# Two-map attention on eight cores: the score matmuls of both maps issued in turn, each in its half of the array's rows

### What does this kernel compute?

```python
SEQ = 2048; DEPTH = 2; HEAD_DIM = 64; DA_HEADS = 4; Q_BLOCK = 128
...
    def block(i):
        q0 = i * Q_BLOCK
        qb = lax.dynamic_slice_in_dim(q, q0, Q_BLOCK, axis=1).astype(jnp.float32)
        s = jnp.einsum('bqhmd,bkhmd->bhmqk', qb, kf) * scale
        rel = (q0 + jnp.arange(Q_BLOCK))[:, None] - k_idx[None, :]
        bias = jnp.moveaxis(table[t5_bucket(rel)][..., :DA_HEADS], -1, 0)
        s = jnp.where(rel >= 0, s + bias[None, :, None], NEG)
        pm = jax.nn.softmax(s, axis=-1)
        w = pm[:, :, 0] - lam * pm[:, :, 1]
        return jnp.einsum('bhqk,bkhe->bqhe', w.astype(v.dtype), v)
```

### What was edited?

For "a", the call for a piece of map 0 now issues the matmuls of both maps, and the call for map 1 returns at once. The order is, for each half of 512 columns, map 0 and then map 1, and after all of them the bias matmuls of map 0 and then of map 1, where the diagonal is near. Before the first of them TensorE waits until both pairs of banks are free. Projections that stood between the two pieces now follow both. VectorE's, ScalarE's and the DMA programs stay as they are, and so does the work of "b" and "c".

```diff
@@ -728,9 +728,12 @@
             m, c0, w = pieces(JOBS[n])[p]
             pair = 2 * (piece_no[0] % 2)
             piece_no[0] += 1
-            if pair in pair_free:
-                fs, fk = pair_free[pair]
-                pe.wait_ge(fs.h, fs.at(*fk))
+            if st == "a" and m == 1:
+                return
+            for b in ((pair, (pair + 2) % 4) if st == "a" else (pair,)):
+                if b in pair_free:
+                    fs, fk = pair_free[b]
+                    pe.wait_ge(fs.h, fs.at(*fk))
             if st == "c":
                 kvh, g = hd // 4, hd % 4
                 for half in range(2):
@@ -750,22 +753,40 @@
                 pair_free[pair] = (s_P, (l, n))
                 return
             i = tile_of(st, s)
-            p0, K = (m * 64, 64) if st == "a" else (0, 96)
-            q = qr[hd % 2][p0:p0 + K, i * 128:(i + 1) * 128]
+            if st == "a":
+                last = (w - 1) // 512
+                for half in range(last + 1):
+                    a = c0 + 512 * half
+                    b = min(a + 512, c0 + w)
+                    for mp in range(2):
+                        mm = pe.matmul(PS((pair + 2 * mp) % 4 + half)[:, 0:b - a], qr[hd % 2][mp * 64:mp * 64 + 64, i * 128:(i + 1) * 128],
+                                       kr[hd % 2][mp * 64:mp * 64 + 64, a:b], start=True, stop=True)
+                        if half == last and c0 + w <= (i - 1) * 128:
+                            mm.then_inc(s_S.h, s_S.mark(l, n, p + mp))
+                if c0 + w > (i - 1) * 128:
+                    for mp in range(2):
+                        for half in range(last + 1):
+                            a = c0 + 512 * half
+                            b = min(a + 512, c0 + w)
+                            near = max(a, (i - 1) * 128)
+                            if near < b:
+                                for part in range(2):
+                                    mm = pe.matmul(PS((pair + 2 * mp) % 4 + half)[:, near - a:b - a], ident, bA[:, part, hd, near - (i - 1) * 128:b - (i - 1) * 128],
+                                                   start=False, stop=True, skip_group_check=True)
+                        mm.then_inc(s_S.h, s_S.mark(l, n, p + mp))
+                for mp in range(2):
+                    pair_free[(pair + 2 * mp) % 4] = (s_T, (l, n, p + mp))
+                return
+            q = qr[hd % 2][0:96, i * 128:(i + 1) * 128]
             for half in range((w + 511) // 512):
                 a = c0 + 512 * half
                 b = min(a + 512, c0 + w)
                 ps = PS(pair + half)
-                near = max(a, (i - 1) * 128 if st == "a" else i * 128)
-                mm = pe.matmul(ps[:, 0:b - a], q, kr[hd % 2][p0:p0 + K, a:b], start=True, stop=True)
+                near = max(a, i * 128)
+                mm = pe.matmul(ps[:, 0:b - a], q, kr[hd % 2][0:96, a:b], start=True, stop=True)
                 if near < b:
-                    if st == "a":
-                        for part in range(2):
-                            mm = pe.matmul(ps[:, near - a:b - a], ident, bA[:, part, hd, near - (i - 1) * 128:b - (i - 1) * 128],
-                                           start=False, stop=True, skip_group_check=True)
-                    else:
-                        mm = pe.matmul(ps[:, near - a:b - a], ident, maskB[:, near - i * 128:b - i * 128],
-                                       start=False, stop=True, skip_group_check=True)
+                    mm = pe.matmul(ps[:, near - a:b - a], ident, maskB[:, near - i * 128:b - i * 128],
+                                   start=False, stop=True, skip_group_check=True)
             mm.then_inc(s_S.h, s_S.mark(l, n, p))
             pair_free[pair] = (s_T, (l, n, p))
```

### What did one profiled run look like?

The page is one execution under the profiler, slowest core; times in us unless marked ns, Lnnn a source line. Parts: engine busy times, 40 slices in busy tenths (PEclk is TensorE's granted clock), DMA queues, the critical chain, the costliest instruction groups (busy, mean ns, idle before and its releaser), DMA issues.

```text
span 2644.4 us, 50788 instructions; the slowest of 8 cores (2608.2 to 2644.4 us)
## 1 busy us (share of the span) xinstructions
PE 2196.8 (83%) x15114; PEld 1154.5 (44%) x15114; DVE 1343.8 (51%) x3010; ACT 1350.3 (51%) x2942; POOL 1081.3 (41%) x1930
## 2 busy tenths in 40 slices
PE   0699998867769879998877999977777787999898
PEld 0245555535446334443333555545445532444343
DVE  2334666556764552223562566664777356222255
ACT  3145776667766632222443567665777565222243
POOL 3114544445244014553671545435444510455343
PEclk9877998878789889999998999877978898999999
DMA  9735888678997965672864687885998696477244
GB/s 215 112 61 95 142 129 131 122 129 147 172 154 102 160 100 52 69 76 82 176 174 68 95 133 125 139 147 98 148 169 149 128 154 125 37 77 80 63 139 141
DMA packets 970948, 318.52 MB, mean 120 GB/s; under 512 B 925580, under 2 KB 954680, under 8 KB 970296
## 3 DMA queue, kind: packets, MB, share of 16 engines
q1 hardware_dynamic: 828432, 264.52, 52.3%
q0 software_dynamic: 140672, 49.16, 18.3%
q10 hardware_dynamic: 1576, 1.59, 0.3%
HBM read 137.81 MB, written 25.18 MB: 62 GB/s over the span
## 4 chain that ended last, share of the span: by engine, by line
PE 59%; SPq 11%; issue 7%; DMA 7%; DVE 6%; POOL 6%; ACT 4%; POOLq 0%; DVEq 0%; ACTq 0%
PE ps L596 13%; PE ps L670 7%; PE ps L603 6%; SPq L1618 6%; DMA arena<-arena 6%; PE ps L760 6%; PE ps L791 5%; PE ps L683 4%; PE ps L642 3%; PE ps L615 3%; DVE arena L1072 3%; PE ps L764 3%; PE ps L676 2%; PE ps L739 2%; PE ps L690 2%
## 5 line engine op out<-in xcount | busy, mean ns | idle before, releaser
L1072 DVE TENSOR_SCALAR_CACHE_REDUCE arena<-ps 128x1024 f32<-128x1024 f32 (+7 forms) x512 | 497.6, 988 | 441.5 <-PE ps L764 224.0
L760 PE MATMUL ps<-arena 96*128 96x512 bf16 (+7 forms) x1280 | 395.6, 385 | 140.0 <-DVE arena L1072 134.1
L924 ACT ACTIVATE arena<-arena 128x1152 bf16<-128x1152 f32 (+15 forms) x256 | 306.3, 1197 | 146.8 <-DMA arena<-arena 84.9
L596 PE MATMUL ps<-arena 128*128 128x512 bf16 x1536 | 366.4, 382 | 14.7 <-SPq L568 14.7
L918 ACT ACTIVATE arena<-arena 128x1152 bf16<-128x1152 f32 (+15 forms) x256 | 306.0, 1197 | 107.9 <-DVE arena L1072 103.1
L1251 DVE SCALAR_TENSOR_TENSOR arena<-arena,ps 128x512 f32<-128x512 f32 x192 | 131.9, 687 | 385.0 <-ACT arena L975 381.9
L975 ACT ACTIVATE arena<-ps 128x512 f32<-128x512 f32 x192 | 114.7, 597 | 415.7 <-PE ps L603 415.7
L1072 DVE TENSOR_SCALAR_CACHE_REDUCE arena<-ps,arena 128x128 f32<-128x128 f32 (+7 forms) x256 | 208.1, 816 | 139.2 <-PE ps L764 65.5
L1400 POOL TENSOR_TENSOR arena<-arena 128x512 f32<-128x512 f32 x96 | 121.9, 1270 | 318.2 <-ACT arena L863 318.1
L596 PEld LDWEIGHTS ps<-arena 128*128 128x128 bf16 x1536 | 150.9, 98 | 198.1 <-issue 19.1
L683 PE MATMUL ps<-arena 128*128 128x256 bf16 x1536 | 201.4, 290 | 43.2 <-DMA arena<-w_in 22.2
(11 more groups left out here) (186 smaller groups left out, 3622.8 us busy)
## 6 DMA issues: line engine op xcount, KB each, us to landing
arena<-w_in POOLq DMA_DIRECT2D x68, 256.0 KB, 7.2
arena<-x SPq DMA_DIRECT2D x32, 512.0 KB, 10.7
arena<-arena SPq DMA_TRANSPOSE x716, 3.7
x_scr<-arena SPq DMA_DIRECT2D x16, 512.0 KB, 3.1
arena<-x_scr SPq DMA_DIRECT2D x16, 512.0 KB, 4.3
out<-arena SPq DMA_DIRECT2D x16, 512.0 KB, 3.1
u_scr<-arena SPq DMA_DIRECT2D x14, 512.0 KB, 3.7
arena<-u_scr SPq DMA_DIRECT2D x14, 512.0 KB, 7.4
```

The lines of the kernel that those rows point to most:

```text
L596: pe.matmul(PS(pg), WG[wb][:, kc, br, :], hT[:, kc, tb * 512:(tb + 1) * 512], start=kc == 0, stop=kc == 7)
L760: mm = pe.matmul(ps[:, 0:b - a], q, kr[hd % 2][p0:p0 + K, a:b], start=True, stop=True)
L924: act.activation(out=PB[slot4(n)][:, 0:N], in_=SB[s_slots(n)[0]][:, 0:N], func=AF.Exp, scale=-1.0, bias=mn[:, 4 * (n % 4) + last:4 * (n % ...
L1072: dve.tensor_scalar(out=buf[:, c0:c0 + w], in0=PSP((pair + 2 * p) % 4)[:, 0:w], scalar1=0.0, scalar2=start, op0=ALU.add, op1=ALU.min, accu ...
```

### How long did it take before?

| | |
|---|---|
| time, median of 3 runs | 2632.37 us (2628.42 to 2633.44) |
| time of the profiled execution | 2646.02 us |
| its span, the slowest of 8 cores | 2644.4 us (others from 2608.2) |
| TensorE matmul busy | 2196.8 us (83%) |
| VectorE busy | 1343.8 us (51%) |
| ScalarE busy | 1350.3 us (51%) |
| GpSimd busy | 1081.3 us (41%) |
| TensorE's share of the chain that ended last | 59% |
| granted TensorE clock, mean of each core | 0.904 to 0.919 |
| L760, score matmuls of "a" and "b" | 395.6 us busy, x1280; 140.0 us idle before |
| L1072, VectorE reads of 1,024 columns (+7 forms) | 497.6 us busy, x512; 441.5 us idle before |

### What was predicted before the run?

TensorE was taken to set the pace in the first mixer, except in each layer's last head. Of 54 us of overlap 41 would stay, less 16 us of waiting: 25 us gained, 2,607 us, range 2,585 to 2,632.

### Did it help?

New time over old: 0.9914, so faster.

| | before | after |
|---|---|---|
| median | 2632.33 us (4 runs) | 2610.22 us (4 runs) |
| range of the runs compared | 2628.42 to 2633.44 | 2605.30 to 2612.43 |
| ratio after / before, 95% interval | | 0.9914 (0.9897 to 0.9931) |
| span of the profiled execution, slowest core | 2644.4 | 2610.8 |

The kernel got faster, by 22.1 us between the medians and by 0.86% in the ratio.

What follows compares the result with a forecast made beforehand.

Steps and rivals of the forecast that it cites:

- The cause: First mixer: both maps' score matmuls overlap when nothing stands between them; two of 512 columns take 0.60 us, four 0.61.
- The first term: First mixer's pairs of pieces, 24 a head: overlap wins 6.8 us a head, 54 us over four heads and two layers.
- The second term: First mixer's 64 long jobs: waiting until both maps' banks are free costs 0.25 us more each, 16 us.
- The third step: First mixer: the three heads that TensorE bounds keep some 41 of the 54 us; the last head is not TensorE-bound.
- the clock only as a risk: A lower granted clock takes back half the overlap; with 1 us waits in all 64 long jobs, near 2,645 us.

### Why was the prediction right in total and wrong in its terms?

**The total.** Forecast was 2,607 us and faster; it took 2610.22 us, 22.1 us less than before instead of 25. That the sum came so close is luck: two of its terms were much too small, and one step was wrong.

**The cause was right.** It was said that the two maps' score matmuls, each in its half of the array's rows, overlap as soon as nothing stands between them, and that the change brings this to the parted pieces. It is the main cause: with map 0's bias matmuls put back between the two maps' scores and all else kept, the kernel took 0.39% more than before instead of 0.86% less, and the first mixer's heads 774.2 us instead of 739.6 (765.0 before). TensorE's time in the scores of these heads fell from 160.1 to 87.4 us, and of 320 pairs of score matmuls, one of each map, 320 run side by side instead of 38. The alternation in the change's title has no part in it: with each map's matmuls in one go the heads took 739.3 us.

**The first term was sized too small.** The overlap was put at 54 us over all four heads of both layers: 16 us from the far pairs of pieces, which but for one a head have no bias, and 38 us from the diagonal pairs, where each map also has bias matmuls, at 0.3 us each. TensorE's time in scores and bias fell by 72.7 + 14.4 = 87.1 us. The far pairs were sized well: with their overlap alone the scores took 142.6 us, 17.5 us less than before (the bias matmuls 82.7, 3.1 more). That about half of them overlapped already was too high, though: 38 pairs of score matmuls did, where half of the far ones are 64. The diagonal pairs gave the rest, (142.6 - 87.4) + (82.7 - 65.2) = 72.7 us, or 0.57 us for each of 128. The forecast counted only the overlapped columns. It left out that each change between a half-array matmul (64 rows) and a full-array one (128) costs some 0.1 us (two bias matmuls take 0.32 us ahead of a score and 0.23 us ahead of a product), and a diagonal pair has two such changes fewer, some 0.2 us. The Trainium skill says in "TensorEngine Tiling (Array Packing)", section Key Properties, that a change of tiling mode drains the engine; the traces agree that such a change costs time, this 0.1 us.

**The second term was sized too small as well.** The added waiting was put at 16 us, all in the long jobs (those of over 1,024 keys), mostly in two heads. With the 13 us of overlap that the last head was not to keep, 29 of the 54 us were to be lost. Idle time before scores rose by 52.4 us, from 67.2 to 119.6, in all heads, and before projections by 10.8 us, so 63.2 of the 87.1 us came back. Not all of this need be the price of the wait: a TensorE that is done earlier also waits longer for whatever else bounds a head, and no run parts the two. That waiting for both maps' PSUM banks at once has a price is shown by the kernel before with nothing but that wait: 2707.37 us, 2.65% slower. There TensorE waited for the second bank while the first was free, and then VectorE for TensorE. In the changed kernel the same wait cannot be bought back, though: with map 1's banks awaited only ahead of map 1's scores, 34.5 us less idle time stood against 36.1 us more in the scores, as only 173 to 178 of the 320 pairs of score matmuls still ran side by side, and the heads took 739.0 us instead of 739.6.

**The third step, where the gain stays, failed.** It was said that the three heads that TensorE bounds keep the gain, and that the last one keeps none. The last one, head 3, did keep none (its length changed by +0.3 and -0.9 us in the two layers). But neither did head 2 (-1.1 and +0.1 us), where TensorE was 97% busy before. Head 0 became 7.8 and 6.2 us shorter and head 1 4.6 and 4.4. In head 2 TensorE went from 89.3 us busy to 79.9 on core 3, and the head's length stayed. The runs show three things of it. The overlap is worth 4.0 and 1.3 us there too, but the pieces taken together, without it, make the head 2.9 and 1.4 us longer. The granted clock fell from 1.000 to 0.978 and 0.972, while TensorE's idle time before scores rose from 2.4 and 2.6 us to 7.1 and 6.1; the head's product matmuls took 16.3 and 16.4 us instead of 15.9, so that is a small part. And the chain of waits of the head, 92% TensorE before, is then 66 and 51% transposing DMAs. But with that head's 16 transposing DMAs of latents made plain copies, head 2 got only 0.6 and 2.6 us shorter: a large share of the chain was not a large price, as other waits stood close behind. What else holds the head is not settled.

**In head 1 part of the gain is clock.** The granted clock rose from 0.954 and 0.971 to 0.998 and 0.997, and the same product matmuls took 16.6 us a head instead of 18.8 and 18.2. The forecast had the clock only as a risk, and in this head it went the other way. The clock rose as much (1.000 and 0.997) with the diagonal pairs' overlap taken away; why it rose no run settles.

So the overlap was 87.1 us instead of 54, and what was lost of it 63.2 instead of 29. Both were too small, by a factor of 1.6 and of 2.2, and their errors nearly cancelled; the forecast was close for reasons that were only half right.

### What carries over to other kernels?

Count a group of matmuls that use half of the array's rows by the changes between half-array and full-array use as well as by its columns, and put all half-array ones in a row; the order within the row didn't matter here. Before grouping work that shares double buffers, price the wait for all of them at once: it can turn two engines that worked side by side into two that take turns, and here it left a gain in only two heads of four. A stretch with TensorE at 97% is no promise that it stays the limit when 10% of its work goes; look at the chain of waits in that stretch after the change, and test its largest entry before believing it: a third of the transposing DMAs that made up 66% of the chain were worth 0.6 and 2.6 us of 91.

### What did the runs show of the hardware?

- Two matmuls on opposite halves of the array's rows start 0.004 us apart where the program alternates the halves, and 0.007 us where it issues two matmuls of one half first, and run together: from the first of four to the next full-array matmul it takes 0.538 and 0.543 us. In the second order the third matmul of the program started ahead of the second, as the counter raised by each map's last matmul shows in 44 of 44 groups. "TensorE: Matmul & The Clock Gate" of the Trainium skill, section "Packing small matmuls", gives about 4 ns between the starts of such tiles; the trace agrees where the halves alternate.
- Between a half-array and a full-array matmul in sequence some 0.1 us is lost: a bias matmul of 256 columns is followed by a projection or product after 0.109 us and by a score matmul after 0.205 us (medians in the trace of before, 1,000 and 305 cases over all cores). A score matmul of 64 rows and 512 columns is followed by a full-array one after 0.309 us, and one of 96 rows, in the second mixer, after 0.215 us: the loss goes with the half-array use, not with every change of the number of rows. It shows as well between such a 96-row matmul and a product that uses 64 of the array's columns, 0.309 us.
- Overlapping matmuls relieve TensorE alone. VectorE's reads took 988 ns on average before and after, and 52.4 of the 87.1 us that TensorE saved went into its idle time before scores, which ended with such a read for 115.3 of 117.5 us (core 3). The Trainium skill says in "TensorEngine Tiling (Array Packing)", section PSUM Bottleneck, that tiling speeds up TensorE and not the reading of PSUM; the trace agrees.
